# The scan stage of a layer kernel: mask and running sums of the decays in one product per half bank, the skip term added by VectorE

**Trace summary.** The page is one execution under the profiler, slowest core; times in us unless marked ns, Lnnn a source line. Parts: engine busy times, 40 slices in busy tenths (PEclk is TensorE's granted clock), DMA queues, the critical chain, the costliest instruction groups (busy, mean ns, idle before and its releaser), DMA issues. The chain is left out here.

```text
span 2551.1 us, 30480 instructions
## 1 busy us (share of the span) xinstructions
PE 2408.1 (94%) x11928; PEld 1950.2 (76%) x11928; DVE 1630.2 (64%) x1677; ACT 941.2 (37%) x1100; POOL 269.4 (11%) x260
## 2 busy tenths in 40 slices
PE   6999889799999989999999999999699999999994
PEld 2468778678887978788787888878588888888882
DVE  7353388633343764433984526668888888888876
ACT  5133311233322533001112100031277777777764
POOL 0000000000033310000000001100011212121220
PEclk8999999999999999999999999999699999999997
DMA  5431154312344313111111114543699999999965
GB/s 203 166 120 42 58 192 165 105 44 84 117 147 147 95 59 109 49 44 50 50 42 38 50 46 142 185 155 124 252 346 363 368 360 365 359 374 386 387 267 204
DMA packets 92687, 437.50 MB, mean 171 GB/s; under 512 B 16057, under 2 KB 27593, under 8 KB 77867
## 3 DMA queue, kind: packets, MB, share of 16 engines
q1 hardware_dynamic: 63818, 349.42, 37.3%
q0 software_dynamic: 28768, 86.69, 9.8%
HBM read 401.51 MB, written 55.51 MB: 179 GB/s over the span
## 5 line engine op out<-in xcount | busy, mean ns | idle before, releaser
L390 PE MATMUL ps<-uT_upper_rest,ring_rest 128*128 128x512 f32 x1296 | 512.3, 395 | 0.0
L390 PE MATMUL ps<-uT_upper_rest,mix_upper 128*128 128x512 f32 x768 | 307.3, 400 | 9.8 <-DVE mix_val L2370 5.2
L390 PE MATMUL ps<-uT_rest,mix_upper 128*128 128x512 f32 x768 | 306.0, 398 | 0.0
L390 PEld LDWEIGHTS ps<-uT_upper_rest,ring_rest 128*128 128x128 f32 x1296 | 244.3, 189 | 62.0
L390 PEld LDWEIGHTS ps<-uT_upper_rest,mix_upper 128*128 128x128 f32 x768 | 145.4, 189 | 47.3 <-DVE mix_val L2370 5.7
L390 PEld LDWEIGHTS ps<-uT_rest,mix_upper 128*128 128x128 f32 x768 | 145.4, 189 | 32.9 <-issue 0.5
L1802 ACT ACTIVATE mix_gates<-ps 128x1024 f32<-128x1024 f32 x24 | 24.7, 1027 | 384.0 <-PE ps L390 366.6
L1853 DVE TENSOR_TENSOR mix_prod<-mix_gates,ps 128x1024 f32<-128x1024 f32 x24 | 29.3, 1220 | 209.8 <-PE ps L390 209.8
L2901 PE MATMUL ps<-ex_u_raw_rest,uT_rest 128*128 128x256 f32 x560 | 157.3, 281 | 0.0
L390 PE MATMUL ps<-uT_upper_rest,ssd_upper 128*128 128x512 f32 x336 | 136.8, 407 | 7.6 <-DVE ring_rest L940 7.6
L2899 PE MATMUL ps<-ring_rest,uT_rest 128*128 128x256 f32 (+1 forms) x416 | 135.4, 326 | 3.1 <-DVE uT_rest L3264 2.4
(11 more groups left out here) (467 smaller groups left out, 5554.3 us busy)
## 6 DMA issues: line engine op xcount, KB each, us to landing
sb_spare<-in_ex_g SPq DMA_DIRECT2D x35, 2048.0 KB, 9.4
ex_u_raw<-in_ex_u SPq DMA_DIRECT2D x35, 2048.0 KB, 10.0
sb_merged<-in_ex_d SPq DMA_DIRECT2D x35, 2048.0 KB, 9.3
ring<-in_conv SPq DMA_DIRECT2D x32, 512.0 KB, 3.4
ring<-in_w_gate SPq DMA_DIRECT2D x32, 512.0 KB, 3.4
mix_piece<-in_w_late POOLq DMA_DIRECT2D x32, 512.0 KB, 5.1
ring<-in_w_ssd SPq DMA_DIRECT2D x21, 512.0 KB, 3.4
ring<-in_w_mod SPq DMA_DIRECT2D x16, 512.0 KB, 4.2
```

Source lines behind the costliest of these rows:

```text
L390: last = self.nc.tensor.matmul(out, weight, x[:, k, lo:hi], start=(k == 0 and n == 0), stop=(k == kt - 1 and n == 2))
```

**Timings so far.**

- time, median of 3 runs (lowest, highest): 2550.91 us (2548.29, 2553.35)
- the profiled execution's own time; its span: 2552.99 us; 2551.1 us
- busy share: TensorE, VectorE, ScalarE, GpSimd: 94%, 64%, 37%, 11%
- mean granted clock of TensorE: 0.969 of full speed
- the 8 chunks of the scan: about 814 to 920 us of the span
- start of `off` in the first and the last chunk: 822.8 us, 913.4 us
- TensorE busy from 866 to 878 us (12 us): 11.68 us
- VectorE busy, ScalarE busy in the same 12 us: 9.11 us, 6.52 us

**Computes.**

```python
lower = jnp.tril(jnp.ones((SSD_CHUNK, SSD_CHUNK), dtype=bool))
decay_in = jnp.exp(jnp.where(lower, a_cum[..., :, None] - a_cum[..., None, :], -jnp.inf))
cb = jnp.einsum("bclgn,bcsgn->bgcls", cc, bc.astype(F32))
y_diag = jnp.einsum("bgcls,bgecls,bcsgep->bclgep", cb, decay_in, xc.astype(F32))
y_off = jnp.einsum("bclgn,cbgepn,bgecl->bclgep", cc, h_in, jnp.exp(a_cum))
```

**Change tried.** One unit now holds four heads of one direction, in one bank. A product per half bank (the first or second 64 tokens of each of the four heads) makes the sum and the mask together: rows 0 to 63 of `rows` hold the running sums, rows 64 to 127 hold -BIG times an identity, and `allowed` holds ones above and the mask below. The skip term is no longer a product: VectorE adds it to `off` in SBUF. Unit 3 of a chunk moves to the chunk before, behind the forward output; the first half's mixing waits for four units in place of three; the row loads come in three parts in place of two. The diff:

```diff
@@ -957,7 +957,7 @@
 
 
     nc, a, ring, ps = k.nc, k.a, k.ring, k.ps
-    half, PAIR = SSD_D // 2, 2 * P
+    half, QUAD, UNDER = SSD_D // 2, 4 * P, slice(P // 2, P)
     FIRST = 11
     ARENA = 73344
     n_all = CHUNKS + CTX_CHUNKS
@@ -1057,19 +1057,23 @@
         b_tok = at_byte("b_tok", late + 12288, [P, 2, GROUPS * P])
         rows = at_byte("rows", late + 16384, [P, 2, HEADS * P], F32R)
         b_chan, c_chan = (at_byte(x, late + 28672 + 4096 * q, [P, 2, GROUPS, P]) for q, x in enumerate(("b_chan", "c_chan")))
-        eye, ones = at_byte("eye", late + 36864, [P, P], F32R), at_byte("ones", late + 37376, [P, P], F32R)
-        never = at_byte("never", late + 37888, [P, 2, PAIR], F32R)
+
+        allowed_at = at_byte("allowed", late + 36864, [P, 2, 2, P], F32R)
+
+        def allowed(d, f):
+            return allowed_at[:, d, f, :]
+
         state_b, d_row = at_byte("state_b", late + 39936, [P, 2, SSD_D]), at_byte("d_row", late + 46080, [P, HEADS])
         d_in, blank = sem("d_in"), sem("blank")
         in_early, dt_ready = [sem("in_early0"), sem("in_early1")], sem("dt_ready")
         in_state, in_out = [sem("in_state0"), sem("in_state1")], [sem("in_out0"), sem("in_out1")]
-        in_rows = [sem("in_rows0"), sem("in_rows1")]
+        in_rows = [sem(f"in_rows{q}") for q in range(3)]
         skip_ready, rounded, xend_ready, state_mm, state_read = (sem(x) for x in (
             "skip_ready", "rounded", "xend_ready", "state_mm", "state_read"))
         seg_mm, cb_mm, off_mm, diag_mm = sem("seg_mm"), sem("cb_mm"), sem("off_mm"), sem("diag_mm")
         grown, summed, mixed, off_read, state_done, y_begun, y_done, scan_dve = (sem(x) for x in (
             "grown", "summed", "mixed", "off_read", "state_done", "y_begun", "y_done", "scan_dve"))
-        state_first, out_first = sem("state_first"), sem("out_first")
+        state_first, out_first, skip_added = sem("state_first"), sem("out_first"), sem("skip_added")
 
 
         early = [(0, CHUNKS), (1, CHUNKS + 1), (0, CHUNKS + 1), (1, CHUNKS)] + [(0, c) for c in range(CHUNKS - 1)]
@@ -1241,11 +1245,12 @@
                     at_bank = SEG[(6 * n + u) % 3]
                     if 6 * n + u >= 3:
                         pe.wait_ge(grown, 6 * n + u - 2)
-                    pe.wait_ge(in_rows[u // 3], 16 * (n + 1))
-                    for d in range(2):
-                        out = ps[:, at_bank, d * PAIR:(d + 1) * PAIR]
-                        nc.tensor.matmul(out, eye[:, :], never[:, d, :], start=True, stop=False)
-                        mm = nc.tensor.matmul(out, ones[:, :], rows[:, d, u * PAIR:(u + 1) * PAIR], start=False, stop=True)
+                    quad, d = u // 2, u % 2
+                    pe.wait_ge(in_rows[quad], 16 * (n + 1))
+                    out = ps[:, at_bank, :].rearrange("p (h f t) -> p h f t", h=4, f=2)
+                    given = rows[:, d, quad * QUAD:(quad + 1) * QUAD].rearrange("p (h f t) -> p h f t", h=4, f=2)
+                    for f in range(2):
+                        mm = nc.tensor.matmul(out[:, :, f, :], allowed(d, f), given[:, :, f, :], start=True, stop=True)
                     mm.then_inc(seg_mm, 1)
 
                 def states_out(n, d):
@@ -1256,18 +1261,13 @@
                                               c_chan[:, b, g, :], state[:, g * 192:(g + 1) * 192], start=True, stop=True)
                     mm.then_inc(off_mm, 1)
 
-                def skipped(n, q):
-                    pe.wait_ge(skip_ready, n + 1)
-                    nc.tensor.matmul(ps[:, 3 + q, 0:half], k.const("ident"), skip[:, q * half:(q + 1) * half],
-                                     start=True, stop=False)
-
                 def diagonal(n, q):
                     pe.wait_ge(mixed, 2 * n + q + 1)
                     pe.wait_ge(in_state[n % 2] if n else state_first, 32 * max((n + 1) // 2, 1))
                     for e in range(6):
                         h = 6 * q + e
                         mm = nc.tensor.matmul(ps[:, 3 + q, e * HD:(e + 1) * HD], grow_f[:, n % 2, h, :],
-                                              xs[:, n % 2, h * HD:(h + 1) * HD], start=False, stop=(e == 5))
+                                              xs[:, n % 2, h * HD:(h + 1) * HD], start=True, stop=True)
                     mm.then_inc(diag_mm, 1)
 
                 def forward_out(n):
@@ -1275,12 +1275,13 @@
                     pe.wait_ge(state_done, n + 1)
                     states_out(n, 0)
 
-                pe.wait_ge(rounded, 4)
+                pe.wait_ge(rounded, 8)
                 segments(0, 0)
                 segments(0, 1)
                 pe.wait_ge(turned_ready, reads_until(items - 1) + 2)
                 segments(0, 2)
                 forward_out(0)
+                segments(0, 3)
                 for n in range(CHUNKS):
                     b = n % 2
                     if n:
@@ -1289,14 +1290,12 @@
                         mm = nc.tensor.matmul(ps[:, 2, g * P:(g + 1) * P], b_chan[:, b, g, :], c_chan[:, b, g, :],
                                               start=True, stop=True)
                     mm.then_inc(cb_mm, 1)
-                    segments(n, 3)
                     segments(n, 4)
                     pe.wait_ge(off_read, 2 * n + 1)
                     states_out(n, 1)
                     segments(n, 5)
                     if n:
                         pe.wait_ge(y_done, n)
-                    skipped(n, 0)
                     diagonal(n, 0)
                     pe.wait_ge(off_read, 2 * n + 2)
                     if n + 1 < CHUNKS:
@@ -1305,7 +1304,8 @@
                         for u in range(3):
                             segments(n + 1, u)
                         forward_out(n + 1)
-                    skipped(n, 1)
+                    if n + 1 < CHUNKS:
+                        segments(n + 1, 3)
                     diagonal(n, 1)
 
             @block.scalar
@@ -1385,29 +1385,24 @@
                             split_weights(k, act, None, base, m + 2, upper, cast, w_split)
                         if turns(m - 1):
                             evacuate_turned(m - 1)
-                    if m == convs + 2:
-                        act.wait_ge(raw_turned, 1)
-                        nc.scalar.copy(eye[:, :], k.const("ident")).then_inc(rounded, 1)
-                        nc.scalar.copy(ones[:, :], k.ones[:, :]).then_inc(rounded, 1)
                 nc.scalar.preload_act_table(ACT.Exp)
                 evacuate_turned(items - 1)
                 act.wait_ge(dt_ready, 1)
 
                 def grow(n, u):
+                    quad, d = u // 2, u % 2
                     act.wait_ge(seg_mm, 6 * n + u + 1)
-                    if n == 0 and u == 4:
+                    if n == 0 and u == 5:
                         act.wait_ge(last_out, 32)
-                    if n >= 2:
-                        act.wait_ge(diag_mm, 2 * (n - 2) + u // 3 + 1)
-                    if n >= 1:
-                        act.wait_ge(summed, 2 * (n - 1) + u // 3 + 1)
-                    for d in range(2):
-                        for e in range(2):
-                            h = 2 * u + e
-                            dst = grow_b[:, h, :] if d else grow_f[:, n % 2, h, :]
-                            at_col = d * PAIR + e * P
-                            ins = nc.scalar.activation(dst, ps[:, SEG[(6 * n + u) % 3], at_col:at_col + P], ACT.Exp,
-                                                       bias=at("bias", chunk(n), d, h, h + 1))
+                    if n >= 2 and d == 0:
+                        act.wait_ge(diag_mm, 2 * (n - 2) + min(quad, 1) + 1)
+                    if n >= 1 and d == 1:
+                        act.wait_ge(summed, 2 * (n - 1) + min(quad, 1) + 1)
+                    for e in range(4):
+                        h = 4 * quad + e
+                        dst = grow_b[:, h, :] if d else grow_f[:, n % 2, h, :]
+                        ins = nc.scalar.activation(dst, ps[:, SEG[(6 * n + u) % 3], e * P:(e + 1) * P], ACT.Exp,
+                                                   bias=at("bias", chunk(n), d, h, h + 1))
                     ins.then_inc(grown, 1)
 
                 for n in range(CHUNKS):
@@ -1486,12 +1481,21 @@
                 def prepare():
                     v.wait_ge(rows_out, 32)
                     v.wait_ge(cum_turned, 1)
-                    nc.vector.tensor_scalar(rows[:, :, :].rearrange("p d (h t) -> p (d h) t", t=P),
-                                            k.ones[:, :].unsqueeze(1).broadcast_to([P, 2 * HEADS, P]), 0.0, None,
-                                            ALU.mult).then_inc(blank, 1)
-                    for d, kept in enumerate(("upto", "from")):
-                        nc.vector.tensor_scalar(never[:, d, :].rearrange("p (e t) -> p e t", e=2),
-                                                k.const(kept).unsqueeze(1).broadcast_to([P, 2, P]), 1.0, BIG, ALU.subtract,
+                    nc.vector.tensor_scalar(rows[0:P // 2, :, :].rearrange("p d (h t) -> p (d h) t", t=P),
```

(30 more changed lines are left out.)

**Estimate beforehand.** The prediction took the load of c_chan after VectorE's previous-diagonal addition to close the loop, about 5.8 of 12.3 us. Loop 1.5 plus start 1.6 minus additions 0.5 gave 2.6 us less: 2548.3 us, range 2541 to 2553.

**Outcome.** New time over old: 1.0033, so close to no change.

The kernel takes 2560.02 us after the change (median of 6 runs, 2557.27 to 2561.47), where the kernel before took 2550.73 us (2546.14 to 2554.14) beside it: ratio 1.0033, 95% interval 1.0019 to 1.0046. It is 9.3 us slower. The profiled execution took 2560.3 us, its span is 2558.4 us.

The account below looks back on a forecast made before the run.

Parts of the forecast that it names:

- What bounds the loop: Scan, chunk to chunk: c_chan's load, issued after VectorE's previous-diagonal addition, takes about 5.8 of every 12.3 us, untouched by the change.
- Work ahead of the wait only lengthens it, 0.3 to about 2.3 us: TensorE before c_chan: most of some 2.3 us of issue saved per chunk only lengthens the wait.
- Each chunk 0.25 us less: Behind the c_chan wait: skip products (0.49 us) leave, a masked sum (0.24 us) enters; 1.5 us less over six periods.
- The longer wait drops TensorE to half clock, 3.7 us a chunk: Products behind the c_chan wait, six chunks: half clock adds about 3.7 us, kernel about 2570 us; slower given 0.10.
- The start 1.6 us less: Scan's start: TensorE's 2.81 us skip-term wait goes, first diagonal earlier, state still waits for GpSimd; estimated 1.6 us less.
- VectorE's additions fit in the loop, and cost 0.5 us in the last chunk: VectorE: eight new additions fit before the state arrives; the last chunk's, less an earlier start, costs 0.5 us more.

**Why the prediction was wrong.**

The prediction was 2548.3 us, 2.4 us less than before, with 0.10 for slower. The kernel came out at 2560.0 us, 9.3 us slower than before.

**Main cause.** The change takes some 2 us of TensorE's work per chunk out of a place where TensorE then waits for the load of c_chan anyway. That wait grew from 0.3 to 0.9 us to 2.0 to 2.4 us, and behind it the granted clock was down, near the lower level of 1.2 GHz (0.56 from 841 to 844 us, 0.60 from 856 to 859, 0.61 from 868 to 871). The products behind the wait lie on the loop from chunk to chunk, and became slower: a chunk takes 13.64 us in place of 12.41, 7.4 us over six. With eight products of constants added ahead of the wait (1.9 us of useless work a chunk) the clock stayed at 1.00, four of six chunks took 11.7 to 12.0 us, the profiled scan 105.75 us in place of 113.78, and the kernel 2555.6 us in place of 2560.0. One execution shows it by itself: with GpSimd's two products (skip term and xend) held back until TensorE's second diagonal of the chunk before, the forward output took 1.57 us in two chunks, which took 11.65 and 12.02 us, and 2.92 or 2.93 us in the other four, which took 13.5 to 13.8. The Trainium skill, in "TensorE: Matmul & The Clock Gate", Part 1, says that the default state is the throttled one and that activity releases it. The trace agrees: the clock was 1.00 up to the wait of 2.24 us and 0.56 in the 3 us behind it.

Point by point:

- *What bounds the loop.* Right: the load of c_chan behind the previous diagonal, 5.8 us before, 6.07 after. With that load issued early in the kernel before, a chunk took 11.63 us in place of 12.41 and the kernel 2547.1 us, 4.5 less.
- *Work ahead of the wait only lengthens it, 0.3 to about 2.3 us.* Right: 2.0 to 2.4 us.
- *Each chunk 0.25 us less.* This is the step that failed: each chunk took 1.2 us more. The saving behind the wait was counted at full clock. At full clock it was there (a chunk of 11.91 us in place of 12.20, with the added products), but as it stood the forward output and what follows it up to the scores took 4.57 us in place of 3.33.
- *The longer wait drops TensorE to half clock, 3.7 us a chunk.* Named as the way to a slower kernel, and set aside with the argument that 2.3 us is shorter than the wait of 2.8 us at the start. That argument was false: a wait of 2.0 us was enough. Its price was too high. The clock was down for part of the products, and the loss was 1.7 to 1.9 us a chunk against full clock (13.64 against 11.7 to 12.0), not 3.7.
- *The start 1.6 us less.* Right in mechanism and size, 1.5 us (24.06 to 22.57).
- *VectorE's additions fit in the loop, and cost 0.5 us in the last chunk.* In the loop they did fit: in the chunk at 861 us VectorE was through with them and still idle for 0.22 us before TensorE's product for the state was done. The last chunk cost 1.5 us: the addition lies there in full (0.99 us from start to start), the earlier start reckoned against it did not come, as the backward output ahead of it ran on the low clock, and the last diagonal took 1.99 us after an idle of 3.5 us, where it took 1.55.
- *Not seen: GpSimd.* The skip product no longer waits for TensorE's diagonal, so it and the xend product start while VectorE adds the two directions. In the profiled execution after the change this made one addition last 4.10 us instead of 0.95, in a chunk where the clock was down too, so it cost little beyond that (this chunk took 13.74 us, the next five 13.6 on the average). With b_chan and c_chan loaded early it happened in four of six chunks (4.07 to 4.11 us), which took 15.5 to 15.6 us where the two others took 11.0 and 11.5, and the kernel took 2557.4 us. With GpSimd's two products held back on top of the early loads every chunk took 10.36 us and the kernel 2541.6 us. The Trainium skill, in "SBUF — State Buffer", section "SBUF: two separate sides", says that VectorE's instructions with two inputs in SBUF and GpSimd's contend for a shared pair of ports, and that the one that starts first holds it for its whole instruction while the other is blocked. The trace agrees that one of the two waits, but, by the starts in the profile, which are rough on GpSimd, not that the first one keeps the pair: in two chunks after the change VectorE's addition started 0.36 us ahead of GpSimd, and was once the one held up (4.10 us) and once not (0.95 us, GpSimd's product then 1.92 in place of 1.49).
- *Not seen: the preparation, and the start of the next stage.* The new tables cost VectorE 2.6 us more ahead of the scan, and TensorE lost 1.2 us by it after the change. Behind the scan, the next stage's products reached full rate 4.5 us after their start in place of 2.8, an estimated 0.9 us more.

The two losses hide each other. Taking the wait for c_chan away alone, by early loads, gave 2557.4 us, holding GpSimd back alone 2558.8, and both together 2541.6: the change isn't bad in itself. With early loads on both sides, it is worth 10.6 - 4.5 = 6.1 us, if GpSimd is held back as well.

Left open: which waits drop the clock. With the added products, single waits of 1.54 and 1.61 us left it at full rate. With GpSimd held back alone, two waits of 1.66 and 0.49 us in a chunk left it at full rate, and 1.84 and 0.39 us in the next did not. Open too is what decides which of VectorE and GpSimd is held up, why c_chan landed late (6.7 to 7.1 us after VectorE's addition, in place of about 6) in two chunks of each kernel with added products, and, for the kernel with added products, why its median stayed 4.0 us above that of the kernel before (interval 0.3 to 8.7), where its profiled scan (105.75 us) is level with that of the kernel before (106.40). Some 2 us of it can be the preparation and the start of the next stage, an estimate from the 1.2 and 0.9 us after the change. Neither half of the change was run alone.

**What to carry to other kernels.**

Before work is taken off TensorE, look at what its next wait is for: if that is a load or another engine, the work turns into waiting, and the products behind the wait may then run at the lower clock, so that the kernel ends slower than with the work. Move the load or shorten the loop first, and take the work out then. When a wait on another engine is dropped or moved (here GpSimd's on the diagonal), look at what that engine will now run beside, VectorE's instructions on two SBUF operands above all.

**What the runs showed of the hardware that was not expected.**

- TensorE's clock fell after single waits of 2.0 to 2.4 us, between stretches in which it was busy most of the time; the same eight products then took 1.87 to 2.70 us in place of 1.57, and 2.93 us behind two waits of 1.84 and 0.39 us.
- Useless products on TensorE shortened the profiled scan by 8 us, and the kernel's median by 4.4 us.
- A VectorE addition of two tensors in SBUF (128 x 768) took 4.07 to 4.11 us beside two GpSimd products, in place of 0.95, while the GpSimd products took their usual 1.5 us each; at other times it took 0.95 and the GpSimd product 1.9 to 2.2.
- With the added products, the same group of four loads landed 7.0 and 7.1 us after the addition in two chunks, in place of 5.95 us. In the first of them one issue on SyncE took 1.32 us in place of 0.43, in the second none was slow.
